# Expert stage of a two-layer diffusion step: experts one at a time instead of in pairs

**Profiler page.** One profiled execution on the slowest core, in us unless ns is written; L12 is line 12 of the kernel. 1 busy time (PEld: TensorE's weight loads), 2 busy tenths in 40 slices (PEclk: granted clock), 3 DMA queues, 4 the chain that ended last, 5 costly groups with the idle time before them and its releaser, 6 DMA issues.

```text
span 1094.2 us, 12407 instructions
## 1 busy us (share of the span) xinstructions
PE 814.5 (74%) x4040; PEld 477.3 (44%) x4041; DVE 347.7 (32%) x738; ACT 220.3 (20%) x486; POOL 131.1 (12%) x199
## 2 busy tenths in 40 slices
PE   4799998789951988878229999977897349978710
PEld 2675554457851333322128555544586323333200
DVE  1202104752754222212172020075437612221235
ACT  1300004451120122111232000144402002211120
POOL 0210100100110000002262000000002001000035
PEclk9899998999975999988759999989998569998855
DMA  9952472791436737998472332347110474259531
GB/s 378 367 195 101 174 305 103 308 347 78 154 135 262 295 120 271 361 418 343 155 307 91 132 115 78 107 172 317 58 72 34 156 308 196 112 219 417 226 134 58
DMA packets 35991, 223.79 MB, mean 205 GB/s; under 512 B 4417, under 2 KB 5249, under 8 KB 18529
## 3 DMA queue, kind: packets, MB, share of 16 engines
q1 hardware_dynamic: 19584, 161.79, 37.8%
q0 software_dynamic: 10608, 43.92, 11.2%
q10 hardware_dynamic: 5744, 17.38, 4.0%
HBM read 197.32 MB, written 25.76 MB: 204 GB/s over the span
## 4 chain that ended last, share of the span: by engine, by line
PE 37%; issue 14%; DVE 13%; PEld 11%; DMA 11%; PEldq 5%; ACT 3%; POOL 3%; ACTq 1%; SPq 1%; POOLq 0%; DVEq 0%
PE psum L495 17%; PEld psum L580 6%; PE psum L492 5%; PE psum L618 5%; DMA big<-in_experts 5%; PE psum L636 3%; DMA big<-in_weights 3%; PEld psum L618 2%; DMA shared<-h_rows,gcol 2%; PE psum L444 2%; PE psum L600 1%; POOL lnv L1467 1%; PEldq L664 1%; DMA shared<-moe_rows,ridx 1%; DVE mxs L1144 1%
## 5 line engine op out<-in xcount | busy, mean ns | idle before, releaser
L618 PE MATMUL psum<-big,shared 128*64 128x512 f32 x672 | 169.6, 663 | 31.8 <-DMA big<-in_experts 15.0
L495 PE MATMUL psum<-big 128*128 128x384 f32 x576 | 190.9, 488 | 2.8 <-issue 2.8
L495 PEld LDWEIGHTS psum<-big 128*128 128x128 f32 x576 | 108.6, 190 | 78.6 <-issue 8.3
L618 PEld LDWEIGHTS psum<-big,shared 128*64 128x64 f32 x672 | 56.1, 153 | 131.8 <-issue 125.8
L1420 DVE TENSOR_SCALAR shared<-shared 128x256 f32<-128x256 f32 x21 | 6.2, 294 | 266.7 <-ACT shared L978 266.7
L636 PE MATMUL psum<-big,shared 128*64 128x512 f32 x336 | 82.8, 627 | 10.9 <-ACT shared L983 6.0
L580 PE MATMUL psum<-big 128*128 128x256 f32 x384 | 83.9, 380 | 2.0 <-ACT big L907 1.8
L580 PEld LDWEIGHTS psum<-big 128*128 128x128 f32 x384 | 72.6, 190 | 13.0 <-issue 3.3
L444 PE MATMUL psum<-const,big 128*128 128x128 f32 x160 | 31.6, 309 | 59.8 <-ACT big L792 34.8
L492 PE MATMUL psum<-big 128*128 128x256 f32 x288 | 68.1, 396 | 8.7 <-DMA big<-in_weights 4.8
L458 PE MATMUL psum<-big,condT 128*32 128x256 f32 x768 | 50.5, 399 | 21.6 <-DMA big<-in_weights 16.6
(11 more groups left out here) (207 smaller groups left out, 866.4 us busy)
## 6 DMA issues: line engine op xcount, KB each, us to landing
big<-in_weights SPq DMA_DIRECT2D x80, 1024.0 KB, 7.0
big<-in_experts SPq DMA_DIRECT2D x24, 2048.0 KB, 13.3
big<-in_experts SPq DMA_DIRECT2D x24, 1024.0 KB, 8.8
moe_rows<-shared ACTq DMA_DIRECT2D x21, 512.0 KB, 8.0
moe_rows<-ln_b POOLq DMA_DIRECT2D x4, 2048.0 KB, 18.6
ln_b<-in_ln POOLq DMA_DIRECT2D x4, 1024.0 KB, 6.4
gate_b<-mod_rows POOLq DMA_DIRECT2D x4, 1024.0 KB, 7.8
big<-mod_rows POOLq DMA_DIRECT2D x2, 2048.0 KB, 9.3
```

The lines of the kernel that those rows point to most:

```text
L495: ins = pe.matmul(bank(name)[:, 0:T], w[piece][:, k, part * P:(part + 1) * P], hT[:, k, :], start=(k == 0), stop=(k == KC - 1))
L618: ins = pe.matmul(psD[HALF * h:HALF * h + HALF, :], xT[:, k * P + HALF * h:k * P + HALF * h + HALF], w[h][:, 2 * DE * k:2 * DE * k + 2 * D ...
```

**Old kernel.**

- time, median of 3 runs: 1094.11 us (lowest 1093.81)
- the profiled execution: 1095.89 us, span 1094.2 us
- busy in the span: PE 814.5, PEld 477.3, DVE 347.7, ACT 220.3, POOL 131.1 us
- granted TensorE clock, mean: 0.883 of full speed
- expert stage of layer 1 (first transpose to last down projection): 349.5 to 530.0 us: PE busy 148.3 us, clock 0.91, DMA share 0.73
- expert stage of layer 2: 887.5 to 1044.3 us: PE busy 135.1 us, clock 0.91, DMA share 0.59

**Computes.**

```python
    _, top_e = lax.top_k(masked, TOP_K)
...
    gates = jnp.sum(jax.nn.one_hot(top_e, N_EXPERTS, dtype=jnp.float32) * top_w[..., None], axis=-2).astype(h.dtype)
    a = jnp.einsum('bld,edf->blef', h, w1)
    g = jnp.einsum('bld,edf->blef', h, w3)
    hid = jax.nn.silu(a) * g * gates[..., None]
    return jnp.einsum('blef,efd->bld', hid, w2)
```

**Patch.** Every expert is taken by itself. A block holds up to 128 tokens of one expert; where an expert's last block has up to 64 tokens, it is run as a half block: the up projection splits its output columns and the down projection splits its output columns over the two strips of 64 columns of TensorE, both strips with the same tokens, and gating, second transpose, copies and stores have half the elements. The weights in DRAM are laid out so that each strip finds its columns of both up matrices together. The four weight buffers are a ring of single experts; the load of an expert's up weights waits for the up projection of the last block of the expert four ranks ahead, the load of its down weights for that expert's last down projection. There are two gather buffers, so that a gather is issued one block further ahead. The loop over pairs becomes sixteen stages written out, with branches by the kind of block; a block is stored by two transfers of 512 columns instead of one of 1024; the up loop of a large expert runs the whole down projection ahead of the transposes.

```diff
-PAIRS = E // 2
-
-BLOCKS = (2 * T // HALF + E - 1 + T // HALF) // 2
+
...
-        xg = shared[:, 0:1024]
+        xg = [shared[:, 0:1024], shared[:, 3840:4864]]
...
-
-                    return [sp.value_load(tabu[0:1, T_WHO + 2 * m + h:T_WHO + 2 * m + h + 1], min_val=0, max_val=E - 1)
-                            + L * E for h in range(2)]
-
-                def load_up(who, buffers):
-                    for e, q in zip(who, buffers):
-                        sp.dma_start(expert_w[:, q * EXPERT:q * EXPERT + UP], experts_in[e, :, 0:UP]).then_inc(up_in[q], 16)
-
-                def load_down(who, buffers):
-                    for e, q in zip(who, buffers):
-                        sp.dma_start(expert_w[:, q * EXPERT + UP:(q + 1) * EXPERT], experts_in[e, :, UP:EXPERT])\
-                            .then_inc(down_in[q], 16)
...
-                load_down(who[1:], (1,))
-                for m in range(1, PAIRS):
-                    buffers = [(2 * m + h) % BUFS for h in range(2)]
-                    if m > 1:
-                        sp.wait_ge(up_used, L * PAIRS + (m - 1))
+                load_down(L, 0)
+                load_down(L, 1)
+                for r in range(2, E):
+                    q = r % BUFS
+                    if r >= BUFS:
+                        used = sp.value_load(tabu[0:1, T_START + r - BUFS + 1:T_START + r - BUFS + 2],
+                                             min_val=1, max_val=BLOCKS * DEPTH + 1)
+                        sp.wait_ge(up_full, used)
                         stop_here(sp, "sp")
-                    with sp.If(active > 2 * m):
-                        who = experts(L, m)
-                        if m == 1:
-                            sp.wait_ge(xg_in, (first + L + 1) * 16)
+                    with sp.If(active > r):
+                        load_up(L, r)
+                        if r >= BUFS:
+                            sp.wait_ge(down_full, used)
                             stop_here(sp, "sp")
-                        load_up(who, buffers)
-                        if m > 1:
-                            sp.wait_ge(pair_done, L * STAGES + (m + 1))
-                            stop_here(sp, "sp")
-                        load_down(who, buffers)
+                        load_down(L, r)
...
             def tokens_T(L, i):
-                pe.wait_ge(xg_in, (i + L) * 16)
-                pe.wait_ge(xT_ready, i + L)
...
+                g = i + L
+                pe.wait_ge(xT_ready, g)
+
+                def transposed(b):
+                    pe.wait_ge(xg_in[b], (g + 1) // 2 * 16)
+                    for k in range(KC):
+                        ins = pe.transpose(psA[:, k * P:(k + 1) * P],
+                                           xg[b].rearrange("p (a k) -> p a k", k=KC)[:, :, k], ident)
+                    ins.then_inc(xT_full, 1)
+
+                with pe.If(g % 2 > 0):
+                    transposed(1)
+                with pe.Else():
+                    transposed(0)
+
+            def up_full_block(L, i, w):
                 pe.wait_ge(xT_ready, i + L + 1)
                 pe.wait_ge(hid_ready, i)
                 for k in range(KC):
-                    for h in range(2):
-                        ins = pe.matmul(psD[HALF * h:HALF * h + HALF, :],
-                                        xT[:, k * P + HALF * h:k * P + HALF * h + HALF],
-                                        w[h][:, 2 * DE * k:2 * DE * k + 2 * DE],
+                    ins = pe.matmul(psD, xT[:, k * P:(k + 1) * P], w[:, 2 * DE * k:2 * DE * k + 2 * DE],
+                                    start=(k == 0), stop=(k == KC - 1))
+                ins.then_inc(up_full, 1)
+
+            def up_half_block(L, i, w):
+                pe.wait_ge(xT_ready, i + L + 1)
+                pe.wait_ge(hid_ready, i)
+                for k in range(KC):
+                    for j in range(2):
+                        ins = pe.matmul(psD[HALF * j:HALF * j + HALF, 0:DE], xT[:, k * P:k * P + HALF],
+                                        w[:, 2 * DE * k + DE * j:2 * DE * k + DE * j + DE],
                                         start=(k == 0), stop=(k == KC - 1), skip_group_check=True)
                 ins.then_inc(up_full, 1)

...
+            def hidden_T_full(i):
                 pe.wait_ge(hid_ready, i + 1)
                 for k in range(2):
                     ins = pe.transpose(psB[:, k * P:(k + 1) * P], hid[:, k * P:(k + 1) * P], ident)
                 ins.then_inc(hidT_full, 1)

-            def down(after, w, n):
+            def hidden_T_half(i):
+                pe.wait_ge(hid_ready, i + 1)
+                pe.transpose(psB[:, 0:P], hid[:, 0:P], ident).then_inc(hidT_full, 1)
...
                 for k in range(2):
-                    for h in range(2):
-                        ins = pe.matmul(psC[HALF * h:HALF * h + HALF, 512 * n:512 * n + 512],
-                                        hidT[:, k * P + HALF * h:k * P + HALF * h + HALF],
-                                        w[h][:, UP + D * k + 512 * n:UP + D * k + 512 * n + 512],
+                    for n in range(2):
+                        ins = pe.matmul(psC[HALF * n:HALF * n + HALF, 0:512], hidT[:, HALF * k:HALF * k + HALF],
+                                        w[:, UP + D * k + 512 * n:UP + D * k + 512 * n + 512],
                                         start=(k == 0), stop=(k == 1), skip_group_check=True)
-                if n == 1:
...
-            def stage(L, two, odd):
-
-                w, last_w = buffers(odd), buffers(1 - odd)
-                load = lambda at, low, high: pe.value_load(tabu[0:1, bass.ds(two * 2 + (at + odd), 1)], min_val=low, max_val=high)
-                start = load(T_START, 1, BLOCKS * DEPTH + 1)
-                blocks = load(T_BLOCKS, 0, T // HALF)
-                before = load(T_BLOCKS - 1, 0, T // HALF)
-                for h in range(2):
-                    pe.wait_ge(up_in[2 * odd + h], (L * (E // BUFS) + two + 1) * 16)
-                with pe.If(blocks > 0):
-                    up(L, start, w)
-                with pe.If(blocks < 2):
-                    pe.drain().then_inc(up_used, 1)
-                with pe.If(before > 0):
-                    for h in range(2):
-                        pe.wait_ge(down_in[2 * (1 - odd) + h], (L * (E // BUFS) + two + odd) * 16)
-                    for n in range(2):
-                        down(start, last_w, n)
-                pe.drain().then_inc(pair_done, 1)
-                with pe.If(blocks > 0):
+                ins.then_inc(down_full, 1)
...
+                return load(T_START, 1, BLOCKS * DEPTH + 1), load(T_FULL, 0, TILES), load(T_END, 0, 2)
+
+            def last_down(L, r, end, after):
+
+                with pe.If(end > 0):
+                    pe.wait_ge(down_in[r % BUFS], (L * (E // BUFS) + r // BUFS + 1) * 16)
+                    with pe.If(end > 1):
+                        down_half_block(after, expert_buffer(r))
+                    with pe.Else():
+                        down_full_block(after, expert_buffer(r))
+                    stop_here(pe, "pe")
+
+            def stage(L, r, table, end_before):
+
+                start, full_blocks, end = table
+                w = expert_buffer(r)
+                pe.wait_ge(up_in[r % BUFS], (L * (E // BUFS) + r // BUFS + 1) * 16)
+                with pe.If(full_blocks > 0):
+                    up_full_block(L, start, w)
+                with pe.Else():
+                    with pe.If(end > 0):
+                        up_half_block(L, start, w)
+                    stop_here(pe, "pe")
+                following = expert_table(r + 1) if r < E - 1 else None
+                if r:
+                    last_down(L, r - 1, end_before, start)
+                with pe.If(end > 0):
                     tokens_T(L, start + 1)
-                    hidden_T(start)
-                    with pe.If(blocks > 1):
-                        for h in range(2):
-                            pe.wait_ge(down_in[2 * odd + h], (L * (E // BUFS) + two + 1) * 16)
+                    with pe.If(full_blocks > 0):
+                        hidden_T_full(start)
+                    with pe.Else():
+                        hidden_T_half(start)
+                    with pe.If(full_blocks + end > 2):
+                        pe.wait_ge(down_in[r % BUFS], (L * (E // BUFS) + r // BUFS + 1) * 16)
                         stop_here(pe, "pe")
-                        with pe.Fori(1, blocks) as j:
-                            up(L, start + j, w)
-                            down(start + j, w, 0)
+                    with pe.If(full_blocks > 1):
+                        with pe.Fori(1, full_blocks) as j:
+                            up_full_block(L, start + j, w)
+                            down_full_block(start + j, w)
                             tokens_T(L, start + j + 1)
-                            down(start + j, w, 1)
-                            hidden_T(start + j)
-                        pe.drain().then_inc(up_used, 1)
```

(199 more changed lines are left out.)

90 lines of the change are left out of this document (40 added, 50 removed).

**Outcome.** Slower: a run takes 1.5% more time than it did.

The changed kernel takes 1112.19 us (median of 10 runs, 1103.76 to 1123.86) against 1093.58 us before in the same series: ratio 1.0146, 95% interval 1.0104 to 1.0189. It is slower by 1 to 2%. Forecast were 1104 us and slower as the likeliest way.

A forecast was written before the change was run, and what follows sets the result against it. The prediction put the change in the two expert stages, bound by TensorE's half stages and gaps, not weights: 32 us added, 16 for slots and 6 at the ends removed, so 10 us slower, 1104 us, range 1082 to 1128.

The forecast's parts named there:

- Matmul work is the same per token, and slots are saved: Expert stages: large experts cost the same per token; an estimated three of 42 slots go, about 5.4 us each, 16 us.
- The longer gap costs 1.7 us more: Small experts' up projections: 7.09 us after a gap of 1.63 us, 8.78 after 2.46, so the longer gap costs 1.7 more.
- Weights don't bound it: Expert stages: weight loads, 24 of both parts, are no limit, and a ring by single expert lets them start earlier.
- About 10.4 us: Half stage of a small expert: about 10.4 us, 20.8 for two, 3.5 more than a pair; nine pairs give 32 us.
- The term of the gaps: Within a half stage of a small expert: 2.7 to 3.5 us of gaps, with more branches than before.
- The store: Expert stages: yo has one buffer, and a store took 8.0 us to land, close to the new period; no cost given.
- About 3 us each: Ends of the two expert stages: last down projection and store are halved, saving about 3 us each, 6 us together.
- The sum: Whole kernel: 32 us added, 16 and 6 us removed, so 10 us slower, 1104 us.
- The way to the other side: Small experts: TensorE's gaps shrink to 2 us, clock holds, half stage 9 us, five slots saved: 1078 us; faster 0.22.

**Why the prediction was right in its outcome and short in its reasons.**

**The main cause.** The changed kernel is 1.46% slower because its stages for small experts wait for code. (A small expert is one with a single block of up to 64 tokens; its stage is the half stage of the prediction.) Each of the sixteen stages holds the code of every kind of block, and a small expert jumps over most of it. A branch over unused code that takes 0.2 us took 2.5 to 3.7 us five times, each time while a packet of code was loaded, which adds up to 14 us; the code-loading packets rose from 31 to 79. With that code left out of the stages of the small experts, and nothing else changed but three branches, the kernel took 1092.20 us instead of 1112.19, and in its ratio to the kernel before 0.9952 instead of 1.0146. The Trainium skill says in "Runtime: NRT & Kernel Launch", section "Instruction fetch mechanics", that a taken branch whose target isn't loaded forces a load before execution goes on; this trace agrees, with 3.71 us for one. The Trainium skill names this in the same section as one reason why kernels prefer full unrolling where possible; writing the stages out was not enough here, since their jumps stayed in them.

**The second cause lies behind the first.** With one `yo` buffer, from which a block's result is stored, ScalarE can't copy a block out before the store of the block before it has landed; and the copy of `hidT`, for which TensorE's down projection waits, stands behind it. In the changed kernel ScalarE waited 16.6 us for stores in layer 1, but a second buffer alone gave 1105.55 us, a gain that is not clear of the noise. With the code wait gone, the same buffer took the kernel from 1092.20 to 1066.95 us. Together the two edits give 45 us, the two alone 20 and 7: each wait hid part of the other.

**Matmul work is the same per token, and slots are saved: right, and more than estimated.** The prediction estimated from the block counts that three of 42 half slots (64 tokens of one expert) go; the trace of the changed kernel has 38, so four. Two of them were experts without tokens at the end of the ranking, so that there were sixteen small experts and not eighteen, and two experts' weights less to load. The other two were among the large experts, which gained 11.1 us.

**"The longer gap costs 1.7 us more": right in kind.** The prediction let an up projection after a longer idle time of TensorE be slower. An undisturbed half block's up projection took 3.67 us; after gaps of 3.36 us and more it took 5.0 to 6.4 us, 1.3 to 2.7 more. The granted clock of the small experts in layer 1 was 0.87 of the full 2.4 GHz, and 0.96 with both waits removed.

**"Weights don't bound it": right.** In the changed kernel no up or down projection of an expert waits for weights.

**"About 10.4 us" for a half stage: the term that was wrong.** It was put together from gaps of the pair stages, with "more branches" for a reason. The mean was 11.5 us (184.5 us over 16), and it is a mixture: 8.0 us where nothing waits, up to 15.0 where code or a store is late. The term of the gaps, 2.7 to 3.5 us, was wrong at both ends. Without waits they are 1.2 us (1.00 and 0.20 with that code left out and a second `yo` buffer), since the table that tells a stage its blocks is now read behind the up projection instead of ahead of it. In the kernel before these reads were most of the 2.46 us gap that the prediction took over from the pair stage: three loads of 0.30 us with their register operations, which run from 982.6 to 984.7 us ahead of the up projection at 985.38. No row that it rested on named them:

```profile
L649 PEldq TENSOR_LOAD <-tabu x3: 298/298/300, 982.6 to 984.1; - x3
```

With waits one gap alone reached 4.55. The loading of code isn't in the prediction at all. The store was named (8.0 us to land, "close to the new period"), but had no price.

**"About 3 us each" for the shorter ends: too much.** All that lies outside the stretches of the large and the small experts gained 5.4 us, of which 2.0 before the first block of layer 1; so the ends gave at most 3.4, not 6. The last down projection of layer 1 still waited 5.49 us, for the copy of `hidT` and then, as ScalarE was done 2.08 us earlier, for TensorE's own way through the stage of an expert without tokens.

**The sum.** Forecast were 32 us lost by the small experts and 22 gained elsewhere; the profiled executions show 26.1 (158.4 us before, 184.5 after) and 16.5, so +9.6 against +10. By the ratio of the runs the loss is 16 us, by the medians 18.6. That the sum came out so close was luck: two errors of opposite sign, longer stages than forecast (11.5 us for 10.4) but fewer of them (16 for 18). Sixteen stages of 10.4 us would have lost 8 us instead of 26.1, and with the 16.5 gained elsewhere the kernel would have been faster than before.

**The way to the other side.** The prediction's strongest rival was a half stage of 9 us and five slots saved, for 1078 us. Its own terms (6 us added, 5.4 us for each slot, 6 us at the ends) give 1067 us with five slots; 1078 is what three give. What kept the change from that side are the two waits: without them the stages took 9.5 us on average, 8.0 undisturbed, with four slots saved, and the kernel 1066.95 us.

**What stays open.** How much of the code wait is the jump and how much the amount of code in a short time wasn't separated: leaving the code out removes both. Some gaps in the middle of an up projection had no branch (3.46 us in layer 2, with a packet of code loaded during it), so that jumps are not the whole of it. A loop of short stages gave no answer: it took 1115.67 us, since its table reads put about 3 us into almost every stage.

**What to carry to other kernels.**

When a data-dependent loop is written out, count the code that its commonest case jumps over: here a jump took 0.2 us in most cases, which the copy of `xT` covered, and 2.5 to 3.7 us where a packet of code was loaded during it. When a stage is made shorter, look at every single buffer in it whose release is a transfer: the next copy into it can't start before the transfer has landed. And when two waits overlap, taking away one of them can show little; take away both before judging either.

**What was unexpected of the hardware.**

Branches of TensorE's sequencer mostly took 0.07 to 0.4 us, and up to 3.71 us where a packet of code was loaded during them. Writing the pair stages out raised the code packets of layer 1's expert part from 2 to 8 and cost nothing that can be measured (1.0022, 0.9978 to 1.0065). A table read into a register took 0.30 us for the load alone on TensorE's sequencer, and four of them ahead of an up projection made a gap of about 3 us, after which it ran 5.1 to 6.6 us instead of 3.67.
